# Squares by halves and another order of products, modulation and low parts at five norms

**Profiler page.** One profiled execution on the slowest core, in us unless ns is written; L12 is line 12 of the kernel. 1 busy time (PEld: TensorE's weight loads), 2 busy tenths in 40 slices (PEclk: granted clock), 3 DMA queues, 4 the chain that ended last, 5 costly groups with the idle time before them and its releaser, 6 DMA issues.

```text
span 1335.4 us, 19244 instructions
## 1 busy us (share of the span) xinstructions
PE 1264.9 (95%) x7760; PEld 1080.7 (81%) x7760; DVE 913.2 (68%) x1429; ACT 695.0 (52%) x1132; POOL 77.0 (6%) x126
## 2 busy tenths in 40 slices
PE   7999999999999999999999999999979889899997
PEld 5899988877888887987888876786758876788885
DVE  4464553447888857687888876755796886766665
ACT  5454544446666645766666755334332444455553
POOL 1000000001000001001000001022011301000000
PEclk9999999999999999999999999999989899899999
DMA  9844335556555557257555557212533006555551
GB/s 336 327 172 145 127 126 190 189 186 241 192 189 192 186 200 265 93 190 291 189 190 189 189 189 266 72 64 103 165 124 101 2 1 212 200 189 191 191 200 48
DMA packets 31718, 230.74 MB, mean 173 GB/s; under 512 B 11000, under 2 KB 14704, under 8 KB 18704
## 3 DMA queue, kind: packets, MB, share of 16 engines
q1 hardware_dynamic: 25568, 218.14, 45.3%
q10 hardware_dynamic: 5056, 7.73, 1.6%
q0 software_dynamic: 1008, 3.67, 0.7%
HBM read 225.82 MB, written 3.71 MB: 172 GB/s over the span
## 4 chain that ended last, share of the span: by engine, by line
PE 78%; DVE 12%; ACT 6%; issue 2%; DMA 1%; POOL 1%; SPq 0%; DVEq 0%; POOLq 0%; ACTq 0%
PE ps L436 18%; PE ps L620 16%; PE ps L499 10%; PE ps L440 9%; PE ps L208 8%; PE ps L488 5%; PE ps L587 4%; DVE parts L344 3%; PE ps L559 3%; PE ps L531 2%; ACT parts L340 2%; DMA ring<-in_W 1%; DVE arena L1655 1%; DVE row L1908 1%; DVE arena L1906 1%
## 5 line engine op out<-in xcount | busy, mean ns | idle before, releaser
L344 DVE TENSOR_TENSOR parts<-ring,parts 128x1024 fp32r<-128x1024 f32 x354 | 431.4, 1224 | 278.5 <-ACT parts L340 201.0
L340 ACT ACTIVATE parts<-ring 128x1024 fp32r<-128x1024 f32 x354 | 372.7, 1057 | 296.6 <-PE ps L440 102.6
L436 PE MATMUL ps<-hall,parts 128*128 128x512 f32 x1120 | 395.1, 398 | 5.5 <-DVE hall L293 3.7
L440 PE MATMUL ps<-hall,parts 128*128 128x256 f32 x1120 | 313.8, 280 | 0.0
L620 PE MATMUL ps<-parts 128*128 128x512 f32 x1128 | 262.0, 391 | 8.6 <-DVE parts L375 8.3
L436 PEld LDWEIGHTS ps<-hall,parts 128*128 128x128 f32 x1120 | 211.1, 188 | 58.4 <-issue 3.3
L620 PEld LDWEIGHTS ps<-parts 128*128 128x128 f32 x1128 | 210.0, 188 | 57.9 <-DVE parts L375 12.6
L440 PEld LDWEIGHTS ps<-hall,parts 128*128 128x128 f32 x1120 | 212.3, 190 | 0.0
L499 PE MATMUL ps<-hall,parts 128*128 128x256 f32 x1152 | 140.7, 284 | 0.0
L499 PEld LDWEIGHTS ps<-hall,parts 128*128 128x128 f32 x1152 | 139.0, 192 | 0.6 <-DVE parts L344 0.5
L208 PE MATMUL ps<-arena 128*128 128x128 f32 (+4 forms) x934 | 111.7, 285 | 16.4 <-DMA arena<-in_onehot 6.5
(11 more groups left out here) (213 smaller groups left out, 1066.0 us busy)
## 6 DMA issues: line engine op xcount, KB each, us to landing
ring<-in_W SPq DMA_DIRECT2D x100, 2048.0 KB, 8.3
arena<-distance_tables SPq DMA_DIRECT2D x8, 384.0 KB, 8.0
gains<-in_gains POOLq DMA_DIRECT2D x5, 512.0 KB, 8.1
ring<-in_W SPq DMA_DIRECT2D x4, 512.0 KB, 9.1
arena<-in_gate_w ACTq DMA_DIRECT2D x1, 2048.0 KB, 10.6
matrices<-arena ACTq DMA_DIRECT2D x8, 256.0 KB, 2.3
x<-in_x SPq DMA_DIRECT2D x2, 512.0 KB, 5.3
gates<-in_ada_gate_b POOLq DMA_DIRECT2D x2, 512.0 KB, 6.3
```

The source lines that it names most:

```text
L340: return nc.scalar.activation(unit_weights(n, 0, weights), weights, ACT.Copy)
L344: return nc.vector.tensor_tensor(unit_weights(n, 1, weights), weights, unit_weights(n, 0, weights), ALU.subtract)
L436: last = nc.tensor.matmul(ps[:, b, :].rearrange("p (a b) -> p a b", a=2), w[:, 0, :], hparts[:, :, k, :], start=k == 0, stop=False)
L440: last = nc.tensor.matmul(ps[:, b, 0:S], w[:, 1, :], hparts[:, 0, k, :], start=False, stop=k == KT - 1)
```

**Starting point.**

| what | value |
|---|---|
| time, median of 3 | 1337.15 us |
| span of the profiled execution | 1335.4 us |
| PE busy | 1264.9 us, 95% |
| DVE busy | 913.2 us, 68% |
| ACT busy | 695.0 us, 52% |
| POOL busy | 77.0 us, 6% |
| chain that ended last | PE 78%, DVE 12%, ACT 6% |

**Reference program.**

```python
def rms_norm(x, g):
    xf = x.astype(jnp.float32)
    y = xf * lax.rsqrt(jnp.mean(xf * xf, axis=-1, keepdims=True) + RMS_EPS)
    return (y * g.astype(jnp.float32)).astype(x.dtype)
...
        x = x + rms_norm(h, norm_mix_post[layer])
        h = rms_norm(x, norm_ffn_pre[layer])
        h = conv_ffn(h, ffn_w_up[layer], ffn_conv_w[layer], ffn_conv_b[layer], ffn_w_down[layer])
        x = x + rms_norm(h, norm_ffn_post[layer])
...
def adaln(cond, w, b):
    mod = (jax.nn.silu(cond) @ w + b)[:, None, :]
    return jnp.split(mod, 6, axis=-1)
...
        x = x + g1 * (y[:, CTX_LEN:] @ w_out[layer])
        x = x + g2 * swiglu(modulate(rms_norm_2(x, norm_ffn_g[layer]), sh2, sc2),
                            w_ffn_in[layer], w_ffn_out[layer])
    return rms_norm_2(x, final_g)
```

**Modification.** A projection's last three units: of the first of them, all products of row tile 1 come first and free its buffer; then those of half 0 and of half 1 of the other two. A helper for ScalarE copies the next stage's first unit of weights between the squares of row tiles 0 and 1 and puts the squares of `x` by halves between those of the output; a helper for VectorE subtracts the first unit's low part ahead of the second row tile's residual sum, and the second unit's behind the modulation. TensorE multiplies both modulation chunks at once. Residuals called by `vector` (the third layer's) gain and add half by half. At the norm ahead of the last feed-forward part (`n_ffn2`) the order is written out in place.

```diff
@@ -235,8 +235,8 @@
                 self.index, self.col, self.src, self.scaled, self.dst = index, col, src, scaled, dst
                 self.gain, self.shift, self.ready, self.banks = gain, shift, ready, banks
 
-            def square(self, act, t):
-                for half in range(2):
+            def square(self, act, t, halves=range(2)):
+                for half in halves:
                     self.ready(act, t, half)
                     h = columns(half)
                     nc.scalar.activation(xn[:, t, h], self.src[:, t, h], ACT.Square, scale=D ** -0.5,
@@ -638,10 +638,11 @@
                     pe.wait_ge(S_("low_parts"), self.first + kk + 1)
                     last = self.products(kk, 0, kk % 4 == 3 or kk == self.tiles - 1)
                 last.then_inc(S_("first_rows"), 1)
-                for kk in range(tail, self.tiles):
+                self.products(tail, 1, False).then_inc(S_("parts_used"), 1)
+                for kk in range(tail + 1, self.tiles):
                     last = self.products(kk, 1, False, [0])
                 last.then_inc(S_("first_rows"), 1)
-                for kk in range(tail, self.tiles):
+                for kk in range(tail + 1, self.tiles):
                     self.products(kk, 1, False, [1]).then_inc(S_("parts_used"), 1)
 
             def rows_done(self, eng, t, half):
@@ -667,17 +668,17 @@
 
                 return 2 * (TT * self.index + t) + half + 1
 
-            def square(self, act, t):
-                for half in range(2):
+            def square(self, act, t, halves=range(2)):
+                for half in halves:
                     self.y_ready(act, t, half)
                     nc.scalar.activation(xn[:, t, columns(half)], ps[:, 2 * t + half, :], ACT.Square, scale=D ** -0.5,
                                          accum_out=half_sum(self.col + t, half)).then_inc(S_("out_squared"), 1)
 
-            def gained(self, dve, t):
+            def gained(self, dve, t, halves=range(2)):
 
                 if t == 0:
                     self.gain_ready(dve)
-                for half in range(2):
+                for half in halves:
                     if self.normed:
                         dve.wait_ge(S_("out_squared"), self.step(t, half))
                     else:
@@ -685,12 +686,12 @@
                     h = columns(half)
                     nc.vector.tensor_tensor(xn[:, t, h], ps[:, 2 * t + half, :], self.gain[:, h], ALU.mult).then_inc(S_("out_gained"), 1)
 
-            def add(self, dve, t):
+            def add(self, dve, t, halves=range(2)):
                 if self.normed:
                     c = slice(self.col + t, self.col + t + 1)
                     dve.wait_ge(S_("out_rstd"), TT * self.index + t + 1)
-                dve.wait_ge(S_("out_gained"), self.step(t, 1))
-                for half in range(2):
+                for half in halves:
+                    dve.wait_ge(S_("out_gained"), self.step(t, half))
                     h = columns(half)
                     if self.normed:
                         last = nc.vector.scalar_tensor_tensor(x[:, t, h], xn[:, t, h], smallp[:, c], x[:, t, h], ALU.mult, ALU.add)
@@ -703,8 +704,9 @@
 
             def vector(self, dve):
                 for t in range(TT):
-                    self.gained(dve, t)
-                    self.add(dve, t)
+                    for half in range(2):
+                        self.gained(dve, t, [half])
+                        self.add(dve, t, [half])
 
             def x_ready(self, eng, t, half):
                 eng.wait_ge(S_("out_x"), self.step(t, half))
@@ -1183,27 +1185,28 @@
                     nc_a.activation(gl[j % 2][:, :, :], u[j % 2][:, 0:2, :], ACT.Gelu_apprx_tanh).then_inc(S_("gelu"), 1)
                     high_parts(act, up.upto(j + 1))
 
+            def squares_between(residual, norm, first, rows):
+
+                residual.square(act, 0)
+                high_parts(act, first + 1)
+                residual.square(act, 1, [0])
+                norm.square(act, 0, [0])
+                residual.square(act, 1, [1])
+                norm.square(act, 0, [1])
+                ada_rows(rows[0])
+                norm.square(act, 1)
+                for i in rows[1:]:
+                    ada_rows(i)
+                high_parts(act, first + 2)
+
             p_mix0.scalar(act)
-            r_mix0.square(act, 0)
-            high_parts(act, up_ffn0.first + 2)
-            r_mix0.square(act, 1)
-            n_ffn0.square(act, 0)
-            ada_rows(2)
-            n_ffn0.square(act, 1)
-            high_parts(act, up_ffn0.first + 3)
+            squares_between(r_mix0, n_ffn0, up_ffn0.first, [2])
             n_ffn0.evacuate(act, 0)
             high_parts(act, up_ffn0.upto(0))
             act.dma_start(lgw[:, :, :, :, :], A["gate_w"]).then_inc(S_("gate_w_in"), 16)
             gated_ffn(0, up_ffn0)
             p_ffn0.scalar(act)
-            r_ffn0.square(act, 0)
-            r_ffn0.square(act, 1)
-            n_mix1.square(act, 0)
-            ada_rows(3)
-            n_mix1.square(act, 1)
-            for i in range(4, 5):
-                ada_rows(i)
-            high_parts(act, lin1.first + 2)
+            squares_between(r_ffn0, n_mix1, lin1.first, [3, 4])
             n_mix1.evacuate(act, 0)
             high_parts(act, lin1.first + NPARTS)
 
...
...
@@ -1515,9 +1505,11 @@
             y_out(2)
             y_out(3)
             p_mix2.scalar(act)
+            high_parts(act, up_ffn2.first + 1)
             n_ffn2.square(act, 0)
+            n_ffn2.square(act, 1, [0])
             ada_rows(10)
-            n_ffn2.square(act, 1)
+            n_ffn2.square(act, 1, [1])
             ada_rows(11)
             high_parts(act, up_ffn2.first + 2)
             n_ffn2.evacuate(act, 0)
@@ -1661,31 +1653,29 @@
                     v.tensor_tensor(aT[:, 2 * j:2 * j + 2, :], gl[j % 2][:, :, :], u[j % 2][:, 2:4, :], ALU.mult).then_inc(S_("aT"), 1)
                     low_parts(dve, up.upto(j + 1))
 
+            def residual_between(residual, norm, first, rows):
+
+                residual.gained(dve, 0)
+                residual.add(dve, 0)
+                residual.gained(dve, 1)
+                low_parts(dve, first + 1)
+                residual.add(dve, 1)
+                norm.scale(dve, 0)
+                ada_out(rows[0])
+                norm.scale(dve, 1)
+                for i in rows[1:]:
+                    ada_out(i)
+                low_parts(dve, first + 2)
+
             p_mix0.vector(dve)
-            r_mix0.gained(dve, 0)
-            r_mix0.add(dve, 0)
-            low_parts(dve, up_ffn0.first + 1)
-            r_mix0.gained(dve, 1)
-            r_mix0.add(dve, 1)
-            n_ffn0.scale(dve, 0)
-            n_ffn0.scale(dve, 1)
-            low_parts(dve, up_ffn0.first + 2)
-            ada_out(2)
+            residual_between(r_mix0, n_ffn0, up_ffn0.first, [2])
             n_ffn0.evacuate(dve, 1)
             low_parts(dve, up_ffn0.first + NPARTS)
             low_parts(dve, up_ffn0.upto(0))
 
             gated_ffn(0, up_ffn0)
             p_ffn0.vector(dve)
-            r_ffn0.gained(dve, 0)
-            r_ffn0.add(dve, 0)
-            r_ffn0.gained(dve, 1)
-            r_ffn0.add(dve, 1)
-            n_mix1.scale(dve, 0)
-            ada_out(3)
-            n_mix1.scale(dve, 1)
-            low_parts(dve, lin1.first + 1)
-            ada_out(4)
+            residual_between(r_ffn0, n_mix1, lin1.first, [3, 4])
             n_mix1.evacuate(dve, 1)
             low_parts(dve, lin1.first + NPARTS)
 
...
...
@@ -2160,9 +2137,10 @@
             r_mix2.vector(dve)
             n_ffn2.scale(dve, 0)
             ada_out(10)
+            low_parts(dve, up_ffn2.first + 1)
             n_ffn2.scale(dve, 1)
-            low_parts(dve, up_ffn2.first + 1)
             ada_out(11)
+            low_parts(dve, up_ffn2.first + 2)
             dve.wait_ge(S_("modc"), 3)
             n_ffn2.evacuate(dve, 1)
             low_parts(dve, up_ffn2.first + NPARTS)
@@ -2283,19 +2261,19 @@
                 pe.wait_ge(S_("out_gained"), residual.step(0, 1))
                 if residual.normed:
                     pe.wait_ge(S_("out_squared"), residual.step(0, 1))
-                ada(first)
+                for i in range(first, end):
+                    ada(i)
+                pe.wait_ge(S_("out_gained"), residual.step(1, 0))
+                if residual.normed:
+                    pe.wait_ge(S_("out_squared"), residual.step(1, 0))
+                ada_turn(first)
+                norm.tensor(pe, [0])
+                for i in range(first + 1, end):
+                    ada_turn(i)
+                norm.tensor(pe, [1])
                 pe.wait_ge(S_("out_gained"), residual.step(1, 1))
                 if residual.normed:
                     pe.wait_ge(S_("out_squared"), residual.step(1, 1))
-                for i in range(first + 1, end):
-                    ada(i)
-                    ada_turn(i - 1)
-                if end - first == 1:
```

(9 more changed lines are left out.)

**After the run.** Run time went up by 1.7%.

The changed kernel took 1360.84 us (median of 4 runs, 1357.24 to 1368.18), the kernel before 1337.03 us in the same comparison. The ratio is 1.0171, with a 95% interval of 1.0141 to 1.0201: slower by about 23 us. The forecast of no change, with 1333.0 to 1340.0 us, missed.

A forecast was written before the change was run, and what follows sets the result against it. TensorE, busy in 95% of the span, was taken as the bound, with gains or losses only in five joints; joint terms and the last residual summed to -1.5 to +1.5 us, giving 1336.8 us, range 1333.0 to 1340.0 us.

The forecast's parts named there:

- The sum of -1.5 to +1.5 us: Over the five joints and the last residual: the predicted net change in time, between -1.5 and +1.5 us.
- That TensorE is idle only in the joints: Whole kernel: TensorE is busy in 95% of the span, so the change can only act in the five joints.
- about 0.9 us lost: Three joints of one form: the next unit's low part, 1.22 us, delays the residual add where VectorE had waited 0.29 us.
- 0.5 us gained: Same three joints: earlier squares take the first row tile's sums off GpSimd before the second tile's come, 0.5 us gained.
- the forecast 0.3 to 0.8 us: Same three joints: with the changed order of modulation and low part, each comes some 0.3 to 0.8 us later.
- Less about 1.2 us at the norm whose evacuation runs VectorE full: One norm among these joints: about 1.2 us saved, as a low part is already done when VectorE's full evacuation comes.
- 0.4 us less: First joint: 0.4 us shorter, its first low part being already early and two copies no longer standing before the squares.
- 1.2 us later, and is saved after it: Fifth joint: the low part waits behind the modulation sum, 1.2 us later, and that is saved after the joint.
- 0.65 us: Last residual, done by halves: the second add no longer waits, 0.65 us off the two adds.
- The strongest other side: Five joints: delayed first products draw a lower clock, some 1.5 us each, ending at 1345 us; slower by over 0.5%: 0.03.

**Why the prediction was wrong.**

A joint is here the stretch from a projection's last product (the start of the modulation products) to the first matmul of the next stage.

The main cause of the outcome: ScalarE, which works in program order, was made to wait for a weight chunk's DMA in the middle of the norm's chain. The ring holds three chunks. At four of the five norms, two modulation chunks stand ahead of the next stage's first chunk in the stream, so that chunk takes the slot that the last projection chunk frees just as its last unit begins, and its 2 MB take 8.4 us to land (503.52 to 511.93 in the chain of the second norm). The new copy asks for it right behind the first row tile's squares, at about 506. In the kernel before, the same copy came at 513.67, behind all squares, and met landed weights. Three runs show it: with the early copies and low parts alone put back the changed kernel took 1342.18 us; with nothing but the wait for the landing added, the kernel before took 1356.08 us; with all of the changed order kept but that unit read from a resident constant, which leaves its weights out of the computation, it took 1337.20 us. The changed kernel took 1360.84, the one before 1337.03 and, beside the three, 1338.21.

- The step that failed is the one not written: what the copy in front of the squares waits for. The prediction priced the low part made from it at 1.22 us and gave the copy itself neither a price nor a wait. For the copy to run in the idle time between the row tiles it needs its buffer, which the reordered products do free in time, and its data. The sum of -1.5 to +1.5 us had no row of the ring, neither issue nor landing. It should have had 8.4 us from issue to landing against 2.4 us from issue to the place of the copy: some 6 us of standing at each of four joints. Measured were 6.13, 5.93, 6.08 and 10.42 us.
- That TensorE is idle only in the joints, and that the change can only act there: right. The joints' sum went from 45.91 to 71.59 us, against 23.3 us more span.
- The low part between the gained product and the add, "about 0.9 us lost": right, as one can see once the wait is taken away. The add at the second to fourth joints then came 0.76, 0.64 and 0.75 us later than before, counted from the joint's start.
- "0.5 us gained", because the earlier squares let GpSimd finish the first row tile sooner: wrong. Without the landing wait its power step for that tile ended at 4.40 us of the second joint, against 3.92 us before. Its first step started no earlier, and the power step itself took 0.96 us against 0.57. The three joints still took only 0.5 to 0.7 us more each (9.73, 8.96 and 9.48 us against 9.11, 8.30 and 8.94). That this lies within the forecast 0.3 to 0.8 us is in part luck.
- "Less about 1.2 us at the norm whose evacuation runs VectorE full": none of the three joints is shorter. A saving behind a joint is possible and not shown: the stretch behind the third joint was 3.1 us shorter in the changed kernel, the one behind the first 2.4 us longer, and no run says why.
- First joint, "0.4 us less": -0.78 us, right in direction. Only one modulation chunk stands in the stream there, so the next stage's first chunk takes the slot that the projection's last chunk but one had freed, and had landed. That this joint gained where four others lost points at the cause too.
- Fifth joint, "1.2 us later, and is saved after it": +3.89 us with the wait and +0.96 us without it, where the second scaling came 1.14 us later. The copy in front of the squares waited 10.42 us, but most of that lay beside the last products and the sum of `x`, which ended only at 1148.8. The saving after it can't be told from the stretch behind.
- The last residual by halves, "0.65 us": right. From the last unit's first product to the end of VectorE's last instruction the changed kernel took 10.65 us, the one before 11.27.
- The strongest other side was a lower clock, some 1.5 us at each delayed joint, and 1345 us. Its price was right and its cause was not foreseen. Behind the standing the clock fell, to 0.61 in 518.9 to 525.4, with 1.02 us of work for TensorE in the 6.7 us ahead. The second row tile's transposes then started 2.40, 2.26 and 2.25 us behind their scaling at joints two to four, against 0.72, 0.90 and 0.67 before. At the fifth joint they ran at full speed, and without the landing wait all of this was gone. So of the 23 us some 4.6 are, as an estimate from these three differences, the lower clock that the standing brought.
- The landing wait put into the kernel before accounts for 17 of the 23 us, by the ratios 1.0126 and 1.0171 of its run and of the change; the lower clock is in both. The other 6 I read from the timeline, and no run isolates them: the copy (1.06 us) and the low part (1.22 us) come one after the other behind the landing, the copy ahead of the next square at four joints and the low part ahead of the add at three of them.

**What to carry to other kernels.**

A copy moved to an earlier place has two conditions, its buffer and its data; look up both, the second in the load's issue and landing, before an idle gap is counted as free. In a ring, the distance in chunks since the slot was freed tells which instances of one pattern are safe: here one of five. On an engine that works in program order an early wait is paid by everything behind it, so optional work ahead of critical work belongs there only if its input is certain to be present.

**What the runs showed of the hardware.**

The clock fell within the second joint and was back at 1.00 right behind it, in the window of 525.4 to 535. In the changed kernel eight transposes at 518.95 took 1.97 us, and in the kernel before the same eight, at 513.81, took 1.09 us. In the third joint of the changed kernel the granted clock was 0.50 over the whole of 616.7 to 624.9. The Trainium skill, "TensorE: Matmul & The Clock Gate", part 1, says that the clock gate has two states, 1.2 and 2.4 GHz, set by how busy TensorE has been; the trace agrees, with the stretches at 0.50 and at 1.00, and with this factor of 1.8 behind a stretch that was busy for 1.02 of 6.70 us.

GpSimd's first step on a [128 x 1] column took longer beside some work of VectorE than beside other: at the second norm of the changed kernel it took 0.22 us at 513.67, beside a multiply that reads PSUM and SBUF, and 0.87 us at 515.84, beside the low part's subtraction with two SBUF inputs. The Trainium skill, "GPSIMD Engine Reference", section 1, says that GpSimd shares its SBUF interfaces with VectorE and that instructions with two SBUF inputs contend; the trace agrees. No run here varies it by itself.
